# A decoder step with routed experts on one core: an ending with roots on POOL, the half tile stacked on 128 partitions, products of constants in the pause, and rows weighted one tile later

## The chip, the cores and the metric

The kernel runs on one core of one Trainium2 chip. A core has TensorE (PE), VectorE (DVE), ScalarE (ACT), GpSimd (POOL) and SyncE (SP, which here only issues transfers), each with its own instruction stream; they meet at semaphores. The metric is the device time of one execution in microseconds, the median of the runs.

## The reference

The program is one layer of a decoder trunk for 1024 prompt tokens and 64 sample tokens (8 sequences of 8), with a width D of 1024, all in float32. A mixer of three head groups comes first (spatial gating, short convolution, pooling), then cross attention to 256 memory tokens, then the routed experts, then a final norm. What matters here are the last parts:

```python
x = x + cross_attn(rmsnorm(x, g_x), mem_k, mem_v, w_xq, w_xo)
x = x + hier_moe(rmsnorm(x, g_ffn), w_rg, b_rg, w_re, b_re, w_e1, w_e3, w_e2)
...
y = rmsnorm(x, g_final)          # x * rsqrt(mean(x*x) + 1e-6) * g
# hier_moe: top-1 of 4 groups by g_logits, top-2 of its 8 experts by e_logits
top_w = softmax(top_v) * g_gate  # the two weights of a token
y_token = top_w[0] * expert_a(x) + top_w[1] * expert_b(x)
expert(x) = (silu(x @ w_e1) * (x @ w_e3)) @ w_e2     # 32 experts, inner width 256
```

## The kernel before

**Tiles.** The 1088 tokens make nine tiles: eight of 128 prompt tokens, and tile 8 with the 64 sample tokens, the half tile (`NT` = 9, `rows_of(t)` gives 128 or 64). Tokens lie on partitions, and X keeps the residual stream of all nine tiles in SBUF. Accuracy comes from splitting each factor of most products into a high and a low part (three products for one, `product`, L508 to L510); a product left plain is a float32 one by `mm_group` (L476), and the profile shows each plain product as two entries.

**The second half of attention's output product, with routing beside it.** `out_half(t, 1)` makes columns 512 to 1023 of W_xo for tile t on TensorE. In its middle `beside(t)` runs: `tx_sum(t - 1)` transposes the summed X of the tile before into two banks (T 3), which go to YT3, in halves, by a DVE copy (L2129) and an ACT copy (L1171); for t = 5 and 8 it also runs `ranks` and for t = 7 `slots(0)`. Behind the product comes `router(t - 1)`, 16 entries with 40 columns. On DVE the loop over t adds the product to X (`add_residual`, L1820), waits for the square root of the row's mean square from ACT, improves it by Newton (`rstd`, L1598 and L1586 to L1589), adds the bias to the logits of the tile before (`add_bias`, L2003), weights the rows of this tile by root and gain (`normed_rows`, L2090) and copies its transposes. SP stores the weighted rows to DRAM. After tiles 3, 6 and 8 DVE runs `route(b)` for the last three routed tiles (the two experts of each token), and after 4, 7 and 8 `place(b)` (the token's place in an expert's list). The half tile's rows are weighted by the gain (`weighted_rows`, L2099) and scaled by their root on ACT (L1474). From the lists POOL gathers 128 rows for each expert.

**The experts.** For each of 32 experts TensorE makes the up products, transposes the hidden rows and makes the down product into two banks; DVE and ACT split weights and rows. ACT copies the two output banks of an expert into YO (`y_left`), and POOL scatters its rows to `y_dram`, which has two rows for each token, N apart. Tokens beyond 128 for an expert are done in a loop of at most `SPILL` rounds behind the experts, under a condition: the number of rounds is read from `spx`, and is zero for these inputs.

**The ending.** POOL waits until all scatters have landed, increments `o_go`, reads the number of rounds (L2448), passes the condition and increments `s_moe`. All other engines wait for `o_go` and then read the number themselves. DVE makes nine pairs of diagonal matrices DG from the weights w1 and w2 (`diagonals`, L2298). SP loads the two expert rows of each token (Y12, 1 MB for a full tile, three loads under way), in the order of the tiles; then, behind all loads, it stores the results. For each tile and half TensorE makes diag(w1) @ rows1 + diag(w2) @ rows2 (two products of L476, banks 0 and 1 or 2 and 3). DVE adds each half to X (`combine`, L2306). ACT squares a tile with an accumulated sum (L1565) and takes roots for groups of tiles (L1568): `NORMS = [(0, 3), (3, 3), (6, 2), (8, 1)]`. DVE improves the roots of the group and multiplies each of its tiles by root and gain (`finish`, L2319 to L2323), after the add of tiles 3, 6, 8 and at the end. SP stores the tile (L1164).

The order on each engine is written out by hand, and every engine runs its own stream strictly in that order.

Of the kernel before, what the change touches and what calls it, by code (L numbers as in the profile page):

```python
# [77 lines left out]
def trunk_step(nc, i_, o_):  # L78
    ctx = ExitStack()
    with ctx:  # L80
# [176 lines left out]
        for e in range(1, NE):  # L257
# [25 lines left out]
            [v3(regW, 0, 2, D)]  # L283
# [3 lines left out]
        NORMS = [(0, 3), (3, 3), (6, 2), (8, 1)]  # L287
# [139 lines left out]
        o_go = sem("o_go")  # L427
# [17 lines left out]
        s_dia = sem("s_dia")  # L445
# [27 lines left out]
        def _(pe):  # L473
# [360 lines left out]
            def beside(t):  # L834

                if t > 0:
                    tx_sum(t - 1)
                if t in (5, 8):
                    ranks((t - 5) // 3)
                if t == 7:  # L840
                    slots(0)

            for t in range(NT):
                out_half(t, 1, lambda: beside(t))
                if t > 0:
                    router(t - 1)
# [90 lines left out]
            yy(NE - 1)  # L937

            pe.wait_ge(o_go, 1)
            n_spill = pe.value_load(spx[0:1, 16:17], min_val=0, max_val=SPILL)  # L940
            with pe.If(n_spill > 0):
                with pe.Fori(0, SPILL) as q:
                    pe.wait_ge(o_g, 16 * q + 16)
                    tx(0, o_tx)
                    pe.wait_ge(o_w, 16 * q + 16)
                    pe.wait_ge(o_xt, q + 1)
                    ab_plain(o_ab, B_AB[0])
                    pe.wait_ge(o_hid, q + 1)
                    th(0, o_th)
                    pe.wait_ge(o_ht, q + 1)  # L950
                    pe.wait_ge(o_yo, 2 * q + 1)
                    yy_plain(o_y)

            for t in range(NT):
                r = rows_of(t)
                pe.wait_ge(s_dia, t + 1)
                pe.wait_ge(s_xr[t % 3], 48 + 16 * (t // 3 + 1))
                for h in range(2):
                    b = 2 * (t % 2) + h
                    ps = take(("E", t, h), b)  # L960
                    mm_group(ps[0:r, :], [(DG[t][0:r, k, 0:r], Y12[t][0:r, k, 512 * h:512 * h + 512])
                                          for k in range(2)], full[b])
# [3 lines left out]
        def _(sp):  # L966
# [173 lines left out]
            sp.wait_ge(o_go, 1)  # L1140
            n_spill = sp.value_load(spx[0:1, 16:17], min_val=0, max_val=SPILL)
            with sp.If(n_spill > 0):
                with sp.Fori(0, SPILL) as q:
# [11 lines left out]
            for t in range(NT):  # L1155
                r = rows_of(t)
                if t >= 3:
                    sp.wait_ge(s_xr[t % 3], 48 + 16 * (t // 3))
                load(Y12[t][0:r], rows[P * t:P * t + r], s_xr[t % 3])
            for t in range(NT):  # L1160
                sp.wait_ge(s_fo, t + 1)
# [3 lines left out]
            sp.wait_ge(s_fst, 16 * NT)  # L1165
# [3 lines left out]
        def _(act):  # L1169
# [284 lines left out]
            for t in range(NT):  # L1454
# [12 lines left out]
                ps, sg = filled(act, ("T", 3, t, 1))  # L1467
                copy(YT3[t % 3][:, 4:8, 0:r], ps[:, :].rearrange("p (k n) -> p k n", k=4)[:, :, 0:r], sg)
# [78 lines left out]
            y_left(NE - 1)  # L1547
            act.wait_ge(o_go, 1)
            n_spill = act.value_load(spx[0:1, 16:17], min_val=0, max_val=SPILL)
            with act.If(n_spill > 0):  # L1550
                with act.Fori(0, SPILL) as q:
# [7 lines left out]
            for t0, n in NORMS:  # L1559
                for t in range(t0, t0 + n):  # L1560
                    r = rows_of(t)
                    act.wait_ge(s_fadd, t + 1)
                    if t > 0:
                        act.wait_ge(s_fsq, t)
                    nc.scalar.activation(junk[0:r, :], X[0:r, t, :], ACT.Square,  # L1565
                                         accum_out=stat[0:r, t:t + 1]).then_inc(s_fsq, 1)
                act.wait_ge(s_fsq, t0 + n)
                nc.scalar.activation(stat[0:r, 10 + t0:10 + t0 + n], stat[0:r, t0:t0 + n], ACT.Sqrt,  # L1568
                                     scale=1.0 / D, bias=small[0:r, 0:1]).then_inc(s_frt, 1)
# [3 lines left out]
        def _(dve):  # L1573
# [542 lines left out]
            for t in range(NT):  # L2116
                add_residual("O2", t, 1)
                r = rows_of(t)
                if t < NT - 1:
                    rstd(3, t)  # L2120
                    if t > 0:
                        add_bias(t - 1)
                    normed_rows(t)
                else:
                    weighted_rows(t)
                if t >= 3:
                    filled(dve, ("R", t - 3))
                ps, sg = filled(dve, ("T", 3, t, 0))
                nc.vector.tensor_copy(YT3[t % 3][:, 0:4, 0:r],  # L2129
                                      ps[:, :].rearrange("p (k n) -> p k n", k=4)[:, :, 0:r]).then_inc(sg, 1)  # L2130
                if t in (3, 6):
                    route(t // GT - 1)
                if t in (4, 7):
                    place(t // GT - 1)
            add_bias(NT - 2)
# [53 lines left out]
            def spill_columns():  # L2189
# [4 lines left out]
                link(ts_(spx[0:1, 32:48], rs[0:1, 16:32], float(NE), float(NPLACE - 1), ALU.add, ALU.min))  # L2194
# [88 lines left out]
            dve.wait_ge(o_go, 1)  # L2283
            n_spill = dve.value_load(spx[0:1, 16:17], min_val=0, max_val=SPILL)
            with dve.If(n_spill > 0):
                with dve.Fori(0, SPILL) as q:
# [8 lines left out]
            def diagonals(t):  # L2295
                r = rows_of(t)
                for k, w in ((0, w1), (1, w2)):
                    ins = ts_(DG[t][0:r, k, 0:r], ident[0:r, 0:r], w[0:r, t:t + 1], None, ALU.mult)  # L2298
                ins.then_inc(s_dia, 1)
# [14 lines left out]
            def finish(g):  # L2314
                t0, n = NORMS[g]
                r = rows_of(t0)
                dve.wait_ge(s_frt, g + 1)
                a, root, r0, tmp, out = (stat[0:r, c + t0:c + t0 + n] for c in (280, 10, 300, 310, 20))
                link(ts_(a, stat[0:r, t0:t0 + n], 1.0 / D, EPS, ALU.mult, ALU.add))  # L2319
                inv_root(a, root, r0, tmp, out)  # L2320
                for j in range(n):
                    x = X[0:r, t0 + j, :]
                    stt(x, x, out[:, j:j + 1], gfin[0:r, :], ALU.mult, ALU.mult).then_inc(s_fo, 1)  # L2323

            for t in range(NT):
                diagonals(t)
            dve.wait_ge(s_cst, 32)
            for t in range(NT):
                combine(t)
                if t in (3, 6, 8):  # L2330
                    finish({3: 0, 6: 1, 8: 2}[t])
            finish(3)
# [3 lines left out]
        def _(g):  # L2336
# [105 lines left out]
            rows_out(NE - 1)  # L2442
            for s in range(2):
# [4 lines left out]
            n_spill = g.value_load(spx[0:1, 16:17], min_val=0, max_val=SPILL)  # L2448
# [10 lines left out]
            g.sem_inc(s_moe, 1)  # L2459
            g.wait_ge(s_outs, 16 * 6)  # L2460
# [99 lines left out]
```

## Time and profile before

| | |
|---|---|
| median of 3 runs | 1086.43 us (1086.29 to 1087.43) |
| profiled execution | 1090.14 us, span 1088.3 us |
| mean granted TensorE clock | 0.975 |
| busy share of the span: PE, DVE, ACT, POOL | 95%, 60%, 49%, 16% |
| bytes moved | 203 MB, 187 GB/s over the span |

The span runs from the first instruction to the end of the last one, and all times of the rows below are from its start. A busy share is a mean over stages with quite different limits: the experts' stage (about 726 to 1034) is two sevenths of the span, and the ending (1034 to 1088.3) is one twentieth. A chain of waits is followed back from the last instruction; "POOLq" is POOL's sequencer, and "issue" time in which no wait shows. Matmuls overlap, so a group of entries ends with an overhang.

### The profile page before, as it was taken

How to read it: one execution, taken by the hardware profiler on the slowest of the kernel's cores; microseconds unless marked ns; L12 is line 12 of the kernel's file. 1: busy time of each engine (PE TensorE's matmuls, PEld its weight loads, DVE VectorE, ACT ScalarE, POOL GpSimd, SP SyncE). 2: the span in 40 equal slices, each digit the busy share in tenths (PEclk: the TensorE clock that was granted, in tenths of full speed). 3: DMA queues.
4: the chain of work that ended last, by engine and by line, in shares of the span. 5: the costliest groups of instructions: out<-in, count | busy, mean ns of one | idle time of the engine just before them, and what ended most of it. 6: DMA issues, size and time to landing. Idle time of an engine off the chain costs nothing. (4 is left out here: it accounts for less than half of the span.)

```text
span 1088.3 us, 14384 instructions
## 1 busy us (share of the span) xinstructions
PE 1033.0 (95%) x5381; PEld 861.6 (79%) x5381; DVE 651.6 (60%) x1209; ACT 535.2 (49%) x915; POOL 177.4 (16%) x135
## 2 busy tenths in 40 slices
PE   8999999999999999999999999959999999999966
PEld 6998998897887689998656878748888888888722
DVE  4526755245654740003754136779999999999537
ACT  6634433314221532114544012268999999999522
POOL 0003221100000022200002100013223466422100
PEclk9999999999999999999999999959999999999988
DMA  9601111225000652104562001269999999999185
GB/s 315 204 1 66 49 39 39 97 92 213 1 1 0 230 176 98 39 20 178 218 262 79 1 39 58 78 235 420 420 419 418 393 398 417 403 401 377 53 327 189
DMA packets 55036, 203.06 MB, mean 187 GB/s; under 512 B 10550, under 2 KB 19247, under 8 KB 41399
## 3 DMA queue, kind: packets, MB, share of 16 engines
q1 hardware_dynamic: 44183, 181.61, 44.1%
q0 software_dynamic: 10784, 20.52, 5.2%
q8 instruction: 44, 0.72, 0.3%
q14 instruction: 25, 0.20, 0.1%
HBM read 189.52 MB, written 28.36 MB: 200 GB/s over the span
## 5 line engine op out<-in xcount | busy, mean ns | idle before, releaser
L510 PE MATMUL bank<-regA_r,regW_r 128*128 128x352 f32 (+1 forms) x456 | 149.4, 328 | 0.0
L509 PE MATMUL bank<-regA_r,regW_r 128*128 128x352 f32 (+1 forms) x456 | 149.3, 327 | 0.0
L1483 ACT ACTIVATE regY_r<-expert_w 128x1024 fp32r<-128x1024 f32 x105 | 109.5, 1063 | 4.7 <-DMA expert_w<-in_we 3.0
L347 POOL TENSOR_TENSOR regW_r<-regW,regW_r 128x1024 fp32r<-128x1024 f32 x19 | 47.6, 2508 | 355.1 <-ACT regW_r L334 355.1
L508 PE MATMUL bank<-expert_w_r,regS_r 128*128 128x512 f32 x256 | 103.6, 405 | 1.4 <-DVE regS_r L2236 1.4
L1483 ACT ACTIVATE regW_r<-expert_w 128x1024 fp32r<-128x1024 f32 x87 | 90.8, 1062 | 5.3 <-PE bank L510 2.9
L2218 DVE TENSOR_TENSOR expert_w_r<-expert_w,regY_r 128x1024 fp32r<-128x1024 f32 x74 | 88.8, 1214 | 0.0
L508 PE MATMUL bank<-regY_r,regW_r 128*128 128x352 f32 (+1 forms) x264 | 88.0, 333 | 0.5 <-ACT regB L1171 0.5
L509 PEld LDWEIGHTS bank<-regA_r,regW_r 128*128 128x128 f32 x456 | 86.4, 190 | 0.4
L510 PEld LDWEIGHTS bank<-regA_r,regW_r 128*128 128x128 f32 x456 | 86.0, 189 | 0.0
L1180 ACT ACTIVATE regS<-regX 128x1024 f32<-128x1024 f32 (+1 forms) x17 | 18.0, 1059 | 123.4 <-DVE regX L1820 123.4
L510 PE MATMUL bank<-regW_r,regA_r 128*128 128x384 f32 (+3 forms) x216 | 76.4, 354 | 0.0
L2408 POOL DMA_INDIRECT regW<-normed_tokens,idx x32 | 41.9, 1309 | 206.8 <-DVE idx L2147 119.6
L1820 DVE TENSOR_TENSOR regX<-regX,bank 128x512 f32<-128x512 f32 (+1 forms) x36 | 24.0, 685 | 79.5 <-PE bank L510 71.8
L510 PE MATMUL bank<-regY_r,regA_r 128*128 128x512 f32 (+1 forms) x180 | 71.0, 394 | 0.0
L509 PE MATMUL bank<-regY_r,regB_r 128*128 128x512 f32 (+1 forms) x180 | 70.8, 393 | 0.0
L510 PE MATMUL bank<-regY_r,regS_r 128*128 128x512 f32 x180 | 70.4, 391 | 0.0
L1896 DVE TENSOR_REDUCE stat<-bank 128x2 f32<-128x512 f32 x16 | 11.0, 690 | 93.9 <-PE bank L679 93.9
L2218 DVE TENSOR_TENSOR expert_w_r<-expert_w,regW_r 128x1024 fp32r<-128x1024 f32 x54 | 64.5, 1214 | 0.0
L508 PE MATMUL bank<-regB_r,regW_r 128*128 128x352 f32 (+1 forms) x192 | 63.0, 328 | 0.0
L509 PE MATMUL bank<-regY_r,regS_r 128*128 128x512 f32 x148 | 57.8, 390 | 0.0
L508 PEld LDWEIGHTS bank<-expert_w_r,regS_r 128*128 128x128 f32 x256 | 48.6, 190 | 10.9 <-DVE regS_r L2236 1.8
(349 smaller groups left out, 2437.3 us busy)
## 6 DMA issues: line engine op xcount, KB each, us to landing
expert_w<-in_we SPq DMA_DIRECT2D x96, 1024.0 KB, 10.2
regY<-in_cache_mem_v SPq DMA_DIRECT2D x6, 1024.0 KB, 7.1
regW<-in_wbc SPq DMA_DIRECT2D x11, 512.0 KB, 3.5
regS<-in_x_prompt SPq DMA_DIRECT2D x8, 512.0 KB, 6.9
regX<-in_x_prompt SPq DMA_DIRECT2D x8, 512.0 KB, 6.5
regW<-in_wq SPq DMA_DIRECT2D x8, 512.0 KB, 3.6
regA<-in_kct SPq DMA_DIRECT2D x4, 1024.0 KB, 7.9
normed_tokens<-regS SPq DMA_DIRECT2D x8, 512.0 KB, 2.6
```

The costliest lines, as they stand in the source:

```text
L347: eng.tensor_tensor(lo, raw, hi.bitcast(F32), ALU.subtract).then_inc(w_lo[name], 1)
L508: nc.tensor.matmul(out, stays[0], moves[1], start=first, stop=False)
L509: nc.tensor.matmul(out, stays[1], moves[0], start=False, stop=False)
L510: ins = nc.tensor.matmul(out, stays[0], moves[0], start=False, stop=last)
L1180: nc.scalar.activation(dst[0:r, :], src[0:r], ACT.Square, accum_out=stat[0:r, c:c + 1]).then_inc(s_sq[s], 1)
L1483: nc.scalar.activation(part_hi[u % HI], part_raw[n % RAW], ACT.Copy).then_inc(m_wh, 1)
L1820: tt(x, x, ps[0:r, :], ALU.add).then_inc(sg, 1)
L1896: link(nc.vector.tensor_reduce(stat[:, 276:278], ps[:, :].rearrange("p (a m) -> p a m", a=2), axis=AX.X, op=ALU.max, negate=True))
L2218: tt(part_lo[n % RAW], part_raw[n % RAW], part_hi[u % HI].bitcast(F32), ALU.subtract).then_inc(m_ul, 1)
L2408: g.indirect_dma_start(out=XG[s], out_offset=None, in_=xn_dram, in_offset=bass.IndirectOffsetOnAxis(ap=ix[:, 0:1], axis=0), bounds_check=l ...
```

## The change

- Routing: DVE weights the rows of tile t - 1 behind the add of tile t and ahead of tile t's root; both transposed halves of tiles 0 to 7 are copied by ACT; `ranks` runs ahead of `out_half` of tiles 5 and 8 instead of in its middle.
- The last expert's output: ACT copies bank 0 and DVE copies bank 1.
- The number of spill rounds: all engines wait for a semaphore of its own, `o_spx`, which DVE increments during expert 26, and read it then. `o_go` is awaited only inside the condition.
- Products of constants: behind the last expert TensorE makes ten plain products of 512 columns from `ones` and `cst` into bank 7, whose result nobody reads.
- The half tile comes first in the ending. Its two rows for each token are stacked, the first on partitions 0 to 63 and the second on 64 to 127 (Y8, two loads of 64 rows), and the two diagonals are stacked alike (DG8, 128 x 64), so that one product per half makes the weighted sum.
- Norm: no groups; for each tile ACT squares (scale D ** -0.5), POOL makes the root in six dependent operations on a column (add eps, power -0.5, and one Newton step), and DVE multiplies by root and gain. This `finish` comes behind the next tile's add. The last tile is finished and stored in halves.

```diff
-        NORMS = [(0, 3), (3, 3), (6, 2), (8, 1)]
+        ORDER = [NT - 1, *range(NT - 1)]
+        DG8, Y8 = regS[:, 2 * P * NPT:2 * P * NPT + TS], regW[:, 0:D]
...
+                if t == 7:
+                    slots(0)
+
+            for t in range(NT):
                 if t in (5, 8):
                     ranks((t - 5) // 3)
-                if t == 7:
-                    slots(0)
-
-            for t in range(NT):
                 out_half(t, 1, lambda: beside(t))
...
             yy(NE - 1)
-
-            pe.wait_ge(o_go, 1)
+            pe.wait_ge(drained[7], uses[7])
+            for _ in range(10):
+                nc.tensor.matmul(bank[7][:, :], ones, cst[:, 0:512], start=True, stop=True)
+
+            pe.wait_ge(o_spx, 1)
             n_spill = pe.value_load(spx[0:1, 16:17], min_val=0, max_val=SPILL)
             with pe.If(n_spill > 0):
+                pe.wait_ge(o_go, 1)
...
+            for n, t in enumerate(ORDER):
+                pe.wait_ge(s_dg, NT + n + 1)
+                pe.wait_ge(s_xr[n % 3], 48 + 16 * (n // 3 + 1) + (16 if n % 3 == 0 else 0))
                 for h in range(2):
-                    b = 2 * (t % 2) + h
+                    b = 2 * (n % 2) + h
                     ps = take(("E", t, h), b)
+                    c = slice(512 * h, 512 * h + 512)
+                    mm_group(ps[0:rows_of(t), :],
+                             [(DG[t][:, k, :], Y12[t][:, k, c]) for k in range(2)] if n > 0 else [(DG8, Y8[:, c])],
+                             full[b])
...
+            for j in range(2):
+                load(Y8[TS * j:TS * j + TS, :], y_dram[N * j + SEQ:N * j + N, :], s_xr[0])
+            for n, t in enumerate(ORDER):
+                if n >= 3:
+                    sp.wait_ge(s_xr[n % 3], 48 + 16 * (n // 3) + (16 if n % 3 == 0 else 0))
+                if n > 0:
+                    load(Y12[t], rows[P * t:P * t + P], s_xr[n % 3])
...
+            t = ORDER[-1]
+            for h in range(2):
+                sp.wait_ge(s_fo, NT + h)
+                sp.dma_start(o_["y_prompt"][0, P * t:P * t + P, 512 * h:512 * h + 512],
+                             X[:, t, 512 * h:512 * h + 512]).then_inc(s_fst, 16)
...
-                ps, sg = filled(act, ("T", 3, t, 1))
-                copy(YT3[t % 3][:, 4:8, 0:r], ps[:, :].rearrange("p (k n) -> p k n", k=4)[:, :, 0:r], sg)
+                for q in range(0 if t < NT - 1 else 1, 2):
+                    ps, sg = filled(act, ("T", 3, t, q))
+                    copy(YT3[t % 3][:, 4 * q:4 * q + 4, 0:r],
+                         ps[:, :].rearrange("p (k n) -> p k n", k=4)[:, :, 0:r], sg)
...
-            y_left(NE - 1)
+            used(act, ("down", NE - 1, 1))
+            act.wait_ge(m_sc[(NE - 1) % 2], 16 * ((NE - 1) // 2))
+            y0((NE - 1) % 2, m_yo0)
...
-            for t in range(NT):
+            for t in range(NT - 1):
                 add_residual("O2", t, 1)
+                if t > 0:
+                    normed_rows(t - 1)
+                rstd(3, t)
+                if t > 0:
+                    add_bias(t - 1)
                 if t in (3, 6):
                     route(t // GT - 1)
                 if t in (4, 7):
                     place(t // GT - 1)
+            normed_rows(NT - 2)
+            add_residual("O2", NT - 1, 1)
+            weighted_rows(NT - 1)
...
+            def finish(n):
+                t = ORDER[n]
+                r = rows_of(t)
+                dve.wait_ge(s_frt, 6 * n + 7)
+                for c in ((slice(0, 512), slice(512, D)) if n == NT - 1 else (slice(0, D),)):
+                    x = X[0:r, t, c]
+                    stt(x, x, stat[0:r, 20 + n:21 + n], gfin[0:r, c], ALU.mult, ALU.mult).then_inc(s_fo, 1)
...
+            for n in range(NT):
+                combine(ORDER[n])
+                if n > 0:
+                    finish(n - 1)
+            finish(NT - 1)
...
+            g.wait_ge(o_spx, 1)
+            n_spill = g.value_load(spx[0:1, 16:17], min_val=0, max_val=SPILL)
             for s in range(2):
                 g.wait_ge(m_sc[s], 16 * (NE // 2))
             g.wait_ge(s_scat, 16 * 2 * NT)
 
             g.sem_inc(o_go, 1)
-            n_spill = g.value_load(spx[0:1, 16:17], min_val=0, max_val=SPILL)
...
+            g.memset(stat[:, 38:39], -0.5).then_inc(s_frt, 1)
+            for n in range(NT):
+                a, y, e, h = (stat[:, c + n:c + n + 1] for c in (300, 20, 280, 310))
+                g.wait_ge(s_fsq, n + 1)
+                g.tensor_scalar(a, stat[:, n:n + 1], EPS, None, ALU.add).then_inc(s_frt, 1)
+                g.wait_ge(s_frt, 6 * n + 2)
+                g.tensor_tensor(h, a, stat[:, 38:39], ALU.pow).then_inc(s_frt, 1)
+                g.wait_ge(s_frt, 6 * n + 3)
+                g.tensor_tensor(e, h, h, ALU.mult).then_inc(s_frt, 1)
+                g.wait_ge(s_frt, 6 * n + 4)
+                g.tensor_tensor(e, e, a, ALU.mult).then_inc(s_frt, 1)
+                g.wait_ge(s_frt, 6 * n + 5)
+                g.tensor_scalar(e, e, -0.5, 1.5, ALU.mult, ALU.add).then_inc(s_frt, 1)
+                g.wait_ge(s_frt, 6 * n + 6)
+                g.tensor_tensor(y, h, e, ALU.mult).then_inc(s_frt, 1)
```

## Rows read from the trace of the kernel before

**Rows 1.** Busy time of each engine by stretch; PEclk is the granted clock.

```profile
760.00:800.00 40.00, 39.94 (x196) 32.99 (x195) 37.59 (x53) 37.09 (x53) 10.57 (x9) 1.00 1.02 420
...
1033.84:1044.66 10.82, 0.00 (x1) 0.03 (x1) 3.54 (x18) 1.08 (x2) 0.97 (x1) 0.70 0.59 197
1044.66:1048.21 3.55, 3.55 (x5) 1.48 (x6) 0.00 (x0) 0.00 (x0) 0.00 (x0) 0.50 1.02 421
```

**Rows 2.** Chain of waits in the pause: start, duration, what.

```profile
1038.21 0.51 POOLq L2448
...
1039.04 0.06 POOLq L2449
...
1039.27 5.30 DMA regB<-expert_rows
```

**Rows 3.** Timeline (start, us, engine, line, operation): copies, loads and products.

```profile
703.30 0.68 DVE L2129 COPY regW<-bank 128x512 f32<-128x512 f32 x1
...
1033.88 1.08 ACT L1171 ACTIVATE regS<-bank 128x512 f32<-128x512 f32 x2 [3.57 <-PE bank L510]
...
1047.14 8.04 SPq L968 DMA_DIRECT2D regY<-expert_rows  x4
...
1060.36 13.90 PE L476 MATMUL bank<-regY,regS 128*128 128x512 f32 x32
...
1074.19 3.64 PE L476 MATMUL bank<-regW,regS 64*64 64x512 f32 x8
```

**Rows 4.** Chain of waits behind the products.

```profile
1076.48 1.21 DVE regX L2306 x2
...
1077.87 1.16 ACT regS L1565 x2
...
1079.64 0.18 DVE stat L1586
...
1083.74 1.28 DVE regX L2323
```

**Rows 5.** Timeline of POOL: its smallest operations and its first subtract.

```profile
0.23 0.10 POOL L2552 MEMSET const-float32-0.0<- 128x1 f32 x1 [0.23 <-issue]
...
1.63 0.28 POOL L2346 IOTA pay<- 128x36 int32 x1
...
57.12 2.39 POOL L347 TENSOR_TENSOR regW_r<-regW,regW_r 128x1024 fp32r<-128x1024 f32 x1 [54.98 <-ACT regW_r L334]
```

**Rows 6.** Groups of the page: busy us, mean ns, idle before.

```profile
L347 POOL TENSOR_TENSOR regW_r<-regW,regW_r 128x1024 fp32r<-128x1024 f32 x19 | 47.6, 2508 | 355.1 <-ACT regW_r L334 355.1
...
L2218 DVE TENSOR_TENSOR expert_w_r<-expert_w,regY_r 128x1024 fp32r<-128x1024 f32 x74 | 88.8, 1214 | 0.0
```

**Rows 7.** Timeline of DVE at the end of routing; idle before in brackets.

```profile
692.90 0.69 DVE L2129 COPY regW<-bank 128x512 f32<-128x512 f32 x1 [0.72 <-PE bank L485]
...
698.35 0.69 DVE L1820 TENSOR_TENSOR regX<-regX,bank 128x512 f32<-128x512 f32 x1
700.59 0.15 DVE L1598 TENSOR_SCALAR stat<-stat 128x1 f32<-128x1 f32 x1 [1.54 <-ACT stat L1183]
...
701.97 0.75 DVE L2090 SCALAR_TENSOR_TENSOR regS<-regX,stat,wst 128x512 f32<-128x512 f32 x1 [0.16 <-DVE lgm L2003]
...
706.21 0.67 DVE L1820 TENSOR_TENSOR regX<-regX,bank 64x512 f32<-64x512 f32 x1
```

**Rows 8.** Timeline of TensorE at the end of routing.

```profile
695.83 1.87 PE L476 MATMUL bank<-wrt,regW 128*128 128x40 f32 x16
...
704.14 1.88 PE L476 MATMUL bank<-wrt,regW 128*128 128x40 f32 x16
706.98 0.97 PE L485 MATMUL bank<-cst,regX 64*128 64x64 f32 x8 [0.97 <-issue]
708.72 1.93 PE L476 MATMUL bank<-wrt,regW 128*64 128x40 f32 x16 [0.76 <-DVE regW L2129]
```

**Rows 9.** Waits of TensorE, 636 to 706: total us, times, longest.

```profile
PE bank L476 <- DVE regW L2129: 0.6, 2, 0.3
```

More of the change, by code:

```diff
@@ L426, in trunk_step @@
         m_yo1 = sem("m_yo1")
-        o_go = sem("o_go")
+        o_go, o_spx = sem("o_go"), sem("o_spx")
         o_w = sem("o_w")
@@ L843, in _ @@
             for t in range(NT):
+                if t in (5, 8):
+                    ranks((t - 5) // 3)
                 out_half(t, 1, lambda: beside(t))
@@ L1154, in _ @@
             rows = y_dram.rearrange("(k n) d -> n k d", k=2)
-            for t in range(NT):
[L1156 to L1161, printed above, removed]
+            for j in range(2):
[5 more added lines that the diff above has]
+                    load(Y12[t], rows[P * t:P * t + P], s_xr[n % 3])
+            for n, t in enumerate(ORDER[:-1]):
+                sp.wait_ge(s_fo, n + 1)
                 dst = o_["y_prompt"][0, P * t:P * t + P, :] if t < NPT else \
@@ L1558, in _ @@
                     y0(0, o_yo)
[L1559 to L1569, printed above, removed]
+            for n, t in enumerate(ORDER):
+                r = rows_of(t)
+                act.wait_ge(s_fadd, n + 1)
+                if n > 0:
+                    act.wait_ge(s_fsq, n)
+                nc.scalar.activation(junk[0:r, :], X[0:r, t, :], ACT.Square, scale=D ** -0.5,
+                                     accum_out=stat[0:r, n:n + 1]).then_inc(s_fsq, 1)
         @block.vector
@@ L2295, in diagonals @@
             def diagonals(t):
[L2296 to L2299, printed above, removed]
+                if t == NT - 1:
+                    link(nc.vector.tensor_copy(stat[TS:P, 39:40], w2[0:TS, t:t + 1]))
+                    ts_(DG8[0:TS, :], ident[0:TS, 0:TS], w1[0:TS, t:t + 1], None, ALU.mult)
+                    ins = ts_(DG8[TS:P, :], ident[TS:P, TS:P], stat[TS:P, 39:40], None, ALU.mult)
+                else:
+                    for k, w in ((0, w1), (1, w2)):
+                        ins = ts_(DG[t][:, k, :], ident, w[:, t:t + 1], None, ALU.mult)
+                ins.then_inc(s_dg, 1)
             def combine(t):
@@ L2312, in combine @@
                         nc.vector.sem_inc(s_fadd, 1)
[L2314 to L2325, printed above, removed]
+            def finish(n):
+                t = ORDER[n]
+                r = rows_of(t)
+                dve.wait_ge(s_frt, 6 * n + 7)
+                for c in ((slice(0, 512), slice(512, D)) if n == NT - 1 else (slice(0, D),)):
+                    x = X[0:r, t, c]
+                    stt(x, x, stat[0:r, 20 + n:21 + n], gfin[0:r, c], ALU.mult, ALU.mult).then_inc(s_fo, 1)
+            link(nc.vector.memset(stat[:, 0:1], 1.0))
+            for t in ORDER:
                 diagonals(t)
             dve.wait_ge(s_cst, 32)
[L2328 to L2332, printed above, removed]
+            for n in range(NT):
+                combine(ORDER[n])
+                if n > 0:
+                    finish(n - 1)
+            finish(NT - 1)
         @block.gpsimd
```

45 lines of the change are left out of this document (17 added, 28 removed).

## The prediction

> **What bounds the kernel now.** I read the page first, then busy time by stage, the chain of waits, and the timelines of the places that the change touches. Through the experts TensorE is busy 39.94 of 40 us at the full granted clock [rows 1]: nothing changes there, so the stage keeps its length and moves with its start. It starts when routing has given the gather its list. Behind it come three pieces: a pause of 10.8 us without a matmul, while the last scatter lands, a go-ahead is given and the first rows load; the nine products, 1044.66 to 1077.83 (1074.19 + 3.64), 33.17 us; and 10.5 us of norm, weighting and store to the span's end at 1088.3 [rows 1 to 4]. So four places are priced: pause, products, tail, end of routing. All times are of the profiled execution, 1090.14 us with a span of 1088.3; the median of the runs is 1086.43, 3.71 lower, and I take savings over unchanged.
>
> **The pause.** The last output copy is two ACT copies in a row, 1.08 us; halved between ACT and DVE it ends with the slower one. A DVE copy of 128x512 out of PSUM takes 0.68 [rows 3], so 1033.88 + 0.68 against 1034.96: 0.4 saved. The go-ahead: with the scatter landed at 1038.21, POOL needs until 1039.27 to read the number of spilled tiles and release SP [rows 2]. The read now stands ahead of the wait; left are an increment, the branch and s_moe, for which I leave 0.25 (from L2449 at 1039.04 to 1039.27): 0.8 saved, bounds 0 (something else holds SP) and 1.0. SP issues its first load at 1039.27 - 1.2 = 1038.05. It issues ten loads instead of nine, the half tile's two of 256 KB first. The first load of 1 MB took 5.30 us; SP keeps three under way, and its fifth went out at the second's landing, 1047.14, 2.57 behind the first's [rows 2, 3]: 2.57 us per MB behind a fixed 2.7. So the half tile lands at 1038.05 + 4.0 = 1042.1 and the first full one at 1038.05 + 6.6 = 1044.65, no later than now: the half tile rides free in the wait. Full tiles then land every 2.57 us against 3.43 of use, and SP's stores stand behind all loads as before.
>
> **The products.** At full clock a tile is 3.43 us: 32 entries in 13.90 us, less the last one's overhang of 0.17, by 4 [rows 3]. Nine are 30.9. The other 2.3 are the half clock of the first 3.55 us (granted 0.50, half of it lost, 1.8) [rows 1] and small gaps. The half tile costs 3.64 today although it has 64 rows; stacked on 128 partitions it is one product per half instead of two, 1.7, and done at about 1044, before the full tile lands. The ten products of constants are two and a half tiles of such work (a tile has four), 8.6 us: from 1033.9 to 1042.5, 0.4 past the half tile's landing, which the wait for the full tile absorbs. If TensorE reads its register only behind them, about 0.7 more by POOL's read [rows 2], the half tile ends at 1044.9: 0.2 lost. I take the clock to stay at 1.00 over the gaps of under 1 us that are left; bounds: all kept, or the 1.8 lost again. TensorE ends at 1044.65 + 8 x 3.43 + 0.17 = 1072.2 against 1077.83: **5.6 saved.**
>
> **The roots and the tail.** POOL's six dependent 128x1 operations are not in the trace. Lower bound: its 128x1 memset, 0.10 [rows 5], so 0.6 in all. Upper: a 128x1024 subtract, 2.5 [rows 6], so 15. The nearest rows are the small ones; an iota over 36 columns takes 0.28 [rows 5]. I take 0.3 each with its hand-over, 1.8. The Trainium skill, GPSIMD Engine Reference, section 3 (Performance versus the Vector engine), has GpSimd about twice as slow as VectorE elementwise; the trace agrees for a large tile, 2508 ns against 1214 for the same subtract [rows 6]. By twice DVE's 0.18 for such a step [rows 4] the chain would be 2.2 and the end 0.4 later.
> For a middle tile the chain is covered, since its root is wanted only when DVE has added the next tile. DVE spends two adds of 0.6 to 0.7 and a weighting of 1.28 on a tile [rows 4], 2.7 of 3.43. It goes add(n), add(n+1), weight(n), add(n+2): two tiles per square with hand-over 1.44, chain c, weighting 1.28 and adds 1.43, so a period of (4.15 + c)/2, which passes 3.43 from c = 2.7 on.
> Behind the last product: add and hand-over 0.74, square with its accumulator 1.35 (0.18 to reach ACT, 1.16 there), POOL 1.9, two halves of the weighting 1.4, and from DVE's end to the span's end 3.3 as now (1085.02 to 1088.3) [rows 4]; both last stores are 256 KB, and the first half's goes 0.7 ahead, about what 256 KB take at 2.57 per MB. That makes 8.7, today it is 10.5: **1.8 saved.** The square root's table load leaves ACT too, off the path.
>
> **The end of routing.** DVE waits 1.54 us for each tile's root (idle before L1598) and then weights its rows, 1.42 for two of 0.75 that overlap; with the previous tile's rows weighted first, they fill the wait [rows 7]. The copy of 0.69, with up to 0.72 of waiting for it, goes to ACT, which does little else here. So route(1), from 693.5 to 698.35, starts 2.8 earlier (1.42 + 0.72 + 0.69) and is done at 695.5, before TensorE has tile 7's product (695.83, where its router starts [rows 8]). place(1), 2.2 us (703.98 to 706.21) [rows 3, 7], is then done at about 701.5 and the rows of tile 7 at 703. Today the second half of O2 of tile 8 is ready when TensorE takes its router at 704.14, but DVE adds it at 706.21, behind place(1) [rows 7, 8]. In the new order the add meets its product at once, and TensorE goes from the router (704.14 + 1.88, less 0.2 of overhang) straight to the transposes: 1.1 ahead of 706.98. DVE's copy, which stood behind the weighted rows, starts at their end, 0.3 more; and TensorE's two waits on DVE's copies, 0.6, vanish [rows 8, 9]. The last router, at 708.72, would start at about 706.8: **1.9 saved**, bounds 0 (another wait takes over) and 2.3. The rank products now stand ahead of the half tile product instead of in its middle, 2 us earlier; route() is done 2 us before them. Without that cover all of TensorE would wait there. SP's store of the last normed rows, the gathers and the weight loads behind them hang on the same chain and shift along; only the first two weight loads hang on TensorE alone.
>
> Sum: 1.9 + 5.6 + 1.8 = 9.3. Span 1079.0, median 1086.43 - 9.3 = **1077.1 us**.
>
> **Rivals.**
> A, the 1.9 of routing is lost: not the list but the first weights and rows hold the experts' start. For it: the first two weight loads hardly move, and the others come with the store of rows. Against it: their splits stand before the gather in time, and TensorE needs rows and transposes first. 1079.0; chance 0.12.
> B, the products of constants don't do what they are for: the clock falls in spite of them, or they run late and hold up the half tile. 1.8 lost, 1078.9; chance 0.08.
> C, POOL stalls once, at its first power. TensorE has banks for two tiles ahead of DVE, so it stops only when the first roots are over 5 us late, and DVE wins back 0.7 a tile: a stall of 6, an assumed length, costs about 1.5: 1078.6. The first subtract of the trace, at 57.12, took 2.39, no more than the mean of all 19 [rows 5, 6], which speaks against it. The Trainium skill, GPSIMD Engine Reference, section 2.1 (Instruction dispatch), gives about 6 us for the first call of a freshly loaded kernel; that first subtract shows none. Chance 0.06.
> D, slower than before: each power and its five followers are slow and POOL bounds the ending. From c = 4.15 on POOL alone is the period, and the 9.3 are used up when 8 x (c - 3.43) + (c - 1.8) = 9.3, at c = 4.3, 0.7 an operation. At 1 us each (c = 6) 8 x 2.57 + 4.2 = 24.8 are added: 1101.9. For it: the upper bound lies beyond, and nothing in the trace is like a power. Against it: every small POOL row. Chance 0.05.
> The forecast has the other 0.69.
>
> **How the numbers follow.** Likeliest 1077.1, its own range 1075.5 to 1079. With A, B and C one at a time, the register read (0.2) and twice my price for POOL's steps (1.8): 1075 to 1081.2. A run tells from no change about 0.2%, 2.2 us. Faster by more holds in the forecast, A, B and C, less 0.02 for what they may add up to: 0.93. D gives slower 0.04 and no change 0.01: same 0.03.
>
> **What would show it.** Right: the last router near 706.8 and the first gather 1.9 earlier, with the experts as long as before; SP's first load of rows 4.2 us behind the last expert product instead of 5.4; no granted clock of 0.50 behind it and 3.43 a tile from the first; POOL's six steps within 2 us; under 9 us from the last product to the span's end. Wrong: a POOL chain over 2.7 us with DVE waiting on it, a first full tile more than 6.7 us behind SP's first load, or last transposes in routing that still follow a late add.

## The result

| | before | after |
|---|---|---|
| median of 19 runs each | 1087.43 us (1085.09 to 1090.92) | 1083.56 us (1080.61 to 1086.07) |
| ratio, 95% interval | | 0.9956 (0.9947 to 0.9966), 4.8 us faster |
| profiled execution, span | 1090.14, 1088.3 us | 1082.34, 1080.5 us |
| mean granted clock | 0.975 | 0.983 |

A ratio rests on all runs of both kernels, and a "us faster" here and below is that ratio times the median before; the two medians alone are 3.9 us apart. The forecast was a saving of 9.3 us from 1086.43, 1077.1 with a range of 1075.0 to 1081.2. The change is faster, by about half of that, and the time lies outside the range (by 2.4 us, of which 1.0 is the higher median of the kernel before in these runs). 2.2 us of the difference between the two profiled spans arose before any changed line: the first changed add stands at 638.61 in the one and at 636.45 in the other, and between 634.8 and 638.6 over all profiles. So spans are compared below by stage, each from its own start.

The clock and the busy time of the profile after, by stretch (columns as in [rows 1]):

```profile
702.00:704.00 2.00, 1.42 (x17) 1.26 (x16) 1.55 (x5) 1.42 (x4) 0.00 (x0) 1.00 1.04 289
704.00:706.00 2.00, 1.78 (x22) 1.61 (x21) 1.53 (x12) 1.01 (x1) 0.00 (x0) 1.00 0.94 393
...
1027.55:1036.00 8.45, 8.45 (x21) 3.45 (x19) 4.75 (x21) 0.60 (x1) 1.17 (x2) 1.00 0.49 145
1036.00:1040.38 4.38, 2.04 (x5) 0.49 (x5) 1.36 (x2) 0.49 (x1) 0.00 (x0) 1.00 0.94 340
1040.38:1048.00 7.62, 7.62 (x18) 3.50 (x19) 3.73 (x5) 1.81 (x4) 2.98 (x12) 1.00 1.03 416
```

The half clock behind the experts [rows 1] is gone: 1.00 in every stretch shown. Where [rows 1] had 10.82 us without a matmul, the constants now fill 8.45.

TensorE's timeline answers to [rows 3, 8]: the last two routers (L476, 40 columns) with the transposes between them, then constants, half tile and full tiles.

```profile
700.80 1.87 PE L476 MATMUL bank<-wrt,regW 128*128 128x40 f32 x16
702.60 0.71 PE L485 MATMUL bank<-cst,regX 64*128 64x64 f32 x8
703.89 1.10 PE L476 MATMUL bank<-wrt,regW 128*64 128x40 f32 x16 [0.58 <-DVE regW L2146]
...
1027.39 8.74 PE L940 MATMUL bank<-cst 128*128 128x512 f32 x20
1037.08 1.90 PE L476 MATMUL bank<-regW,regS 128*64 128x512 f32 x4 [0.94 <-issue]
1040.38 13.97 PE L476 MATMUL bank<-regB,regS 128*128 128x512 f32 x32 [1.40 <-issue]
```

The transposes follow router 7 at once, the late add is gone, and the last router takes 1.10 us instead of 1.93, at a granted clock of 1.00 instead of 0.50. This part of the gain does not come every time: with the same routing code it takes 1.58 in e3, 1.79 in e11 and 1.90 in e5, where the clock falls beside it. The full tiles start at 1040.38.

The chain of waits behind the last product (start, duration, what) answers to [rows 4]:

```profile
1068.13 0.70 DVE regX L2328
...
1069.00 1.06 ACT regS L1582
...
1070.24 0.23 POOL stat L2487
...
1070.55 0.58 POOL stat L2489
...
1072.01 0.20 POOL stat L2497
...
1072.24 0.75 DVE regX L2342
1072.99 0.66 DVEq L80
```

Up to here the tail is as forecast: POOL's six steps take 1070.24 to 1072.21, 1.97 us. DVE is done at 1073.65 (its two halves take 1.41 from 1072.24). But the span ends at 1080.5, 6.9 us later, where 3.3 had been expected. The instructions of L80, the end of the program on each engine (engine, operation, shortest/median/longest ns, first and last start), tell why:

```profile
L80 PEldq DRAIN  x1: 6070/6070/6070, 1062.1 to 1062.1; - x1
L80 ACTq DRAIN  x1: 1177/1177/1177, 1069.0 to 1069.0; - x1
L80 POOLq COMPARE_BRANCH  x1: 38/38/38, 1072.0 to 1072.0; - x1
L80 POOLq DRAIN  x1: 8033/8033/8033, 1072.2 to 1072.2; - x1
L80 DVEq DRAIN  x1: 1451/1451/1451, 1072.3 to 1072.3; - x1
L80 SPq COMPARE_BRANCH  x1: 38/38/38, 1075.7 to 1075.7; - x1
L80 SPq DRAIN  x1: 7/7/7, 1075.9 to 1075.9; - x1
```

SP has seen the last store land at 1075.7 and could leave at 1075.9. The drains of DVE, ACT and the weight loader end about when the last operation of that engine is over (1073.75, 1070.2 and 1068.2, with DVE's last weighting over at 1073.65 and the last matmul at 1068.09). POOL's is different: its last operation ends at 1072.21, and its drain runs from 1072.2 for 8.03 us, to 1080.2. All engines meet behind it. The waits of SP after (us in total, times, longest) hold the same 4.5 us:

```profile
SPq L80 <- PEq L80: 4.5, 1, 4.5
...
SPq L80 <- DMA out_y_prompt<-regX: 1.7, 1, 1.7
```

The wait is put down to TensorE, which had long been done; the list of L80 shows POOL's drain. In the kernel before, the same instruction took as long, in nobody's way:

```profile
L80 POOLq DRAIN  x1: 7992/7992/7992, 1039.5 to 1039.5; - x1
...
L80 SPq COMPARE_BRANCH  x1: 38/38/38, 1088.0 to 1088.0; - x1
```

There POOL had left the program at 1039.5, behind the last scatter. The change gave POOL the last root, and so moved 8 us that had been hidden onto the path.

### The profile page after: what moved, and what is told of

It is laid out like the page before. It is cut to its first block, busy times and chain, and to the rows that moved or that the text cites. A ratio compares the mean times of both kernels' runs of the same rounds, so it can differ in the third digit from the quotient of the medians.

```text
span 1080.5 us, 14449 instructions
## 1 busy us (share of the span) xinstructions
PE 1034.5 (96%) x5397; PEld 862.2 (80%) x5397; DVE 645.3 (60%) x1185; ACT 536.7 (50%) x917; POOL 191.2 (18%) x190
## 4 chain that ended last, share of the span: by engine, by line
PE 73%; DVE 6%; ACT 1%; issue 1%; DMA 1%; POOL 0%; DVEq 0%; ACTq 0%; POOLq 0%
PE bank L508 18%; PE bank L510 18%; PE bank L509 18%; PE bank L476 7%; PE bank L485 3%; PE bank L679 3%; PE bank L860 2%; DVE expert_w_r L2232 2%; DVE expert_w_r L2238 1%; PE bank L940 1%; PE bank L730 1%; PE bank L750 1%; PE bank L651 1%; PE bank L888 1%; DMA regY<-in_wvx 1%
## 5 line engine op out<-in xcount | busy, mean ns | idle before, releaser
L2433 POOL DMA_INDIRECT expert_rows<-regS,idx x32 | 38.0, 1186 | 111.8 <-ACT regS L1184 108.3
```

Of the source, the lines that this page charges most:

```text
L2433: g.indirect_dma_start(out=y_dram, out_offset=bass.IndirectOffsetOnAxis(ap=ix[:, 1:2], axis=0), in_=YO[s], in_offset=None, bounds_check=la ...
```

## The experiments

The ending of each profile, in us. The pause is the end of the last expert product to SP's first load of rows, then that load to TensorE's last end, that end to the span's end, and the sum. In e1 and e9 to e12 the profile lacks the last record of the expert product, and its end is taken as 0.04 ahead of the copies of its banks, as in after. Each row is one profile.

| kernel | pause | loads and products | tail | sum |
|---|---|---|---|---|
| before | 5.43 | 38.56 | 10.47 | 54.5 |
| after | 4.98 | 35.57 | 12.40 | 53.0 |
| e1 roots of two tiles off POOL | 5.08 | 35.09 | 7.97 | 48.1 |
| e2 before, POOL leaves late | 5.43 | 38.35 | 15.56 | 59.3 |
| e3 read ahead of the scatter | 5.13 | 35.84 | 12.34 | 53.3 |
| e4 no constants | 5.09 | 36.12 | 12.40 | 53.6 |
| e5 diagonals late | 5.04 | 36.36 | 12.37 | 53.8 |
| e6 gain behind one full tile's rows | 4.20 | 36.93 | 12.36 | 53.5 |
| e7 routing alone | 5.43 | 38.61 | 10.50 | 54.5 |
| e8 ending alone | 4.40 | 36.35 | 12.33 | 53.1 |
| e9 e1, gain behind two full tiles' rows | 4.20 | 36.13 | 8.22 | 48.6 |
| e10 e1, half tile last | 5.08 | 34.81 | 8.98 | 48.9 |
| e11 root of one tile off POOL | 4.99 | 35.66 | 8.90 | 49.6 |
| e12 e10, gain behind two full tiles' rows | 4.20 | 35.03 | 9.01 | 48.2 |

**The tail, e1, e2 and e11.** e1 leaves POOL the roots of the first seven tiles in the order; those of the last two are ACT's square root and five small operations of DVE.

```diff
-                dve.wait_ge(s_frt, 6 * n + 7)
+                if n < NT - 2:
+                    dve.wait_ge(s_frt, 6 * n + 7)
+                else:
+                    dve.wait_ge(s_last, n - (NT - 2) + 2)
+                    link(ts_(a, stat[0:r, n:n + 1], EPS, None, ALU.add))
+                    inv_root(a, root, r0, tmp, out)
...
-            for n in range(NT):          # POOL
+            for n in range(NT - 2):
```

> The changed kernel, but POOL makes the roots of the first seven tiles only; those of the last two come from a square root on ACT (its table loaded ahead) and five short steps on DVE. Theory (POOL's drain): in the changed kernel POOL ends its last step at 1072.2 and its drain at the end of the program takes 8.0 us, so that it and no longer the stores set the end at 1080.5. With POOL done about 6.8 us earlier, the stores set the end again: 8.0 to 8.4 us from the last product to the span's end instead of 12.4, 4.2 us faster. Rival (the two half stores, or the meeting of the engines at the end, cost this): the 12.4 stay, less 0.5 for the shorter chain.

Measured: 1077.73 us against 1088.45 for the kernel before, ratio 0.9914 (0.9894 to 0.9934), 9.4 us faster than before (7.2 to 11.5) where after is 4.8 (3.7 to 5.8). The list of L80 for e1:

```profile
L80 POOLq DRAIN  x1: 8035/8035/8035, 1065.2 to 1065.2; - x1
...
L80 SPq COMPARE_BRANCH  x1: 38/38/38, 1075.5 to 1075.5; - x1
```

POOL's drain is over at 1073.2, ahead of the last store, and the tail falls from 12.40 to 7.97. The other roots have no part in this: DVE starts the last halves 4.10 us behind the last product in e1 (1067.93 to 1072.03) and 4.14 in after. With the drain taken away, after's span would end at 1076.1 (SP's branch at 1075.7 and the 0.4 that e1 has behind it), a tail of 8.0. So the 4.4 us are the drain.

e2 is the kernel before with one wait, so that POOL leaves when DVE has weighted all tiles:

```diff
+            g.wait_ge(s_fo, NT)
             g.wait_ge(s_outs, 16 * 6)
```

> The kernel before with one wait more: POOL, which has nothing left to do, waits for the last of DVE's weightings before it leaves. Theory (the drain costs POOL 8.0 us whenever it leaves, whatever it did): DVE ends 3.3 us ahead of the span's end there, POOL leaves then and drains for 8.0, so the span grows by about 4.9 us. Rival (the drain is long because POOL arrives early and waits for others in it, as for the transfers under way, or only behind steps that it computed): no change, or under 1 us.

Measured: 1092.77 us, ratio 1.0040 (1.0027 to 1.0054), 4.4 us slower. The list of L80 for e2:

```profile
L80 POOLq DRAIN  x1: 7992/7992/7992, 1081.1 to 1081.1; - x1
L80 SPq COMPARE_BRANCH  x1: 38/38/38, 1083.9 to 1083.9; - x1
...
L80 DVEq EVENT_SEMAPHORE  x1: 21/21/21, 1089.3 to 1089.3; - x1
```

A POOL that did nothing but wait, for some 45 us, still drains 7.99 us. The tail is 15.56 instead of 10.47, 5.1 longer. The drain does not come from the small operations of the roots.

e11 is e1 with one tile's root taken from POOL and not two:

```diff
-            for n in range(NT - 2):      # POOL
+            for n in range(NT - 1):
```

> e1 with one tile's root made by ACT and DVE and not two, so POOL leaves the program one tile later. Theory (a fixed 8.0 us between POOL's last instruction and the end of its drain): POOL's drain starts about 3.5 us later than in e1 (1068.7 against 1065.2 on e1's scale), ends at 1076.7 where the last store lands at 1075.5, and the span ends 0.8 to 1.3 us later than e1's; ratio to before 0.992 to 0.993. Rival (the drain ends a fixed time behind the last engine or waits for the rest): the same as e1 within 0.2 us, or as after.

Measured: 1080.23 us, ratio 0.9931 (0.9907 to 0.9956). The list of L80 for e11:

```profile
L80 POOLq DRAIN  x1: 8035/8035/8035, 1070.2 to 1070.2; - x1
...
L80 SPq DRAIN  x1: 7/7/7, 1076.5 to 1076.5; - x1
L80 DVEq EVENT_SEMAPHORE  x1: 21/21/21, 1078.4 to 1078.4; - x1
```

POOL is done at 1078.2, 1.7 behind SP; the tail is 0.9 longer than e1's. The end moves with POOL's last instruction, as a fixed 8 us behind it.

**The two halves of the change, e7 and e8.** e7 is the kernel before with the hunks of routing (the rows weighted one tile later, the copies by ACT, `ranks` ahead), e8 is after without them. Of the routing hunks, the core:

```diff
# in e7 added to before, in e8 taken out of after
                 add_residual("O2", t, 1)
+                if t > 0:
+                    normed_rows(t - 1)
                 rstd(3, t)
...
-                normed_rows(t)
```

> The kernel before with the routing part of the change alone: the rank products ahead of the half, both copies on ACT, rows weighted behind the next add. The changed kernel's profile has the first gather 3.5 us earlier, counted from the stage's first add (79.75 against 83.23). Theory (this gain is carried through the experts unchanged): 3.3 to 3.6 us faster, ratio 0.997. Rival (the ending or the experts' transfers take it back): within 1 us of the kernel before.

> The change without its routing part. Theory (POOL's drain eats most of the ending's gain): 1.3 to 1.6 us faster than before, ratio 0.9986; from the last expert product to the span's end 53.0 us as in the changed kernel. Rival (the parts need each other): further from 1.5 than 1 us.

Measured: e7 1085.18 us, ratio 0.9972 (0.9961 to 0.9983), 3.0 us faster (1.8 to 4.2); e8 1087.1 us, ratio 0.9986 (0.9972 to 1.0000), 1.5 us (0 to 3.0). 3.0 and 1.5 add up to 4.5, where the whole change has 4.8. The two intervals overlap, but the profiles say the same. From the first changed add to the first gather they have 83.2 (before), 82.8 (e2 and e8, which have its routing), 79.8 (e7 and after), and 80.2 to 80.5 in the three profiles with a slow last router; the ending has 54.5 before and 53.1 in e8. So routing brought 2.2 to 3.5 us, and the whole ending 1.4.

**The pause, e3 to e6, and e9.** After's pause is 0.45 shorter than before, not the 1.2 that were forecast. Timeline of POOL after: the last two scatters and the first instruction behind the wait for them.

```profile
1024.51 0.97 POOL L2433 DMA_INDIRECT expert_rows<-regS,idx  x1 [7.45 <-ACT regS L1184]
1029.04 0.97 POOL L2433 DMA_INDIRECT expert_rows<-regS,idx  x1 [3.56 <-DVE regS L2299]
1032.62 0.20 POOL L2483 MEMSET stat<- 128x1 f32 x1 [2.60 <-DMA expert_rows<-regS,idx]
```

From the last scatter's start to its landing are 3.21 us, where the kernel before needs 2.49 (1035.72 to 1038.21, the start of the chain's piece in [rows 2]). The go-ahead behind the landing is as short as forecast, 0.28. Four neighbours of the scatter were moved, one at a time: POOL's read of the register (e3, put ahead of the scatter's issue), the constants (e4, left out), the diagonals on DVE (e5, made behind `o_go`), and the load of the final gain, 512 KB, which SP issues 1.45 us ahead of the scatter (e6).

```diff
# e3
+            n_spill = g.value_load(spx[0:1, 16:17], min_val=0, max_val=SPILL)
             rows_out(NE - 1)
# e4
-            for _ in range(10):
-                nc.tensor.matmul(bank[7][:, :], ones, cst[:, 0:512], start=True, stop=True)
# e5
             link(nc.vector.memset(stat[:, 0:1], 1.0))
+            dve.wait_ge(o_go, 1)
             for t in ORDER:
# e6 (in e9 the test is n == 2)
             used(sp, ("down", NE - 1, 1))
-            load(gfin, i_["gfin"], s_cst)
...
                     load(Y12[t], rows[P * t:P * t + P], s_xr[n % 3])
+                if n == 1:
+                    load(gfin, i_["gfin"], s_cst)
```

> The changed kernel with POOL's read of the number of spill rounds ahead of the issue of the last scatter instead of behind it. Theory (the read on POOL holds up the descriptors of the scatter that has just been issued: 3.21 us from its issue to its landing against 2.49 before): 2.5 again, SP's first load of rows 4.3 us behind the last expert product instead of 5.0, 0.7 faster. Rival (the scatter landed late by chance): 3.2 and 5.0 stay.

> The changed kernel without the ten products of constants. Theory: the clock falls in the pause, about 4 us behind the last product, and the first products run at 0.50; the half tile takes 3.4 instead of 1.9 but hides in the wait for the first full tile, which then still starts at half clock: TensorE ends 0.5 to 1.5 us later, from the first load's issue, than the 35.6 of the changed kernel. Rival (the constants hold the loads up or delay the half tile): no difference, or earlier.

> The changed kernel with DVE's diagonals held until the last scatter has landed, as in the kernel before (there they ran from 1039.32, in the changed kernel from 1029.1, beside the last scatter). Theory (DVE's work beside it slows the scatter, 3.2 us from issue to landing against 2.5): 2.5 again, and SP's first load of rows 4.3 us behind the last expert product instead of 5.0. Rival (something else, as the load of the final gain that is under way): 3.2 and 5.0 stay.

> The changed kernel with SP's load of the final gain (512 KB, issued just behind the last expert product) moved behind the first full tile's rows. Theory (the scatter waits behind this load): 2.5 us from the scatter's issue to its landing, SP's first load 4.3 us behind the last product. Rival (DVE's diagonals): 3.2 and 5.0 stay. Either way the third tile's rows come 1.3 us later, which has cover.

Measured, by single times: 1081.8, 1083.22, 1084.11 and 1083.65 us, all within the runs of after (1080.61 to 1086.07), so the traces must tell. From the scatter's start to SP's first load: after 3.49, e3 3.64, e4 3.60, e5 3.55, e6 2.71 (e1, e10 and e11, with the gain's load where after has it: 3.50 to 3.60). Timeline of SP in e6, from the pause on, with the scatter at 1029.70:

```profile
1032.41 1.10 SPq L973 DMA_DIRECT2D regW<-expert_rows  x2
1033.55 0.59 SPq L973 DMA_DIRECT2D regB<-expert_rows  x1
1034.19 0.46 SPq L973 DMA_DIRECT2D regA<-in_gfin  x1
1034.69 6.82 SPq L973 DMA_DIRECT2D regB<-expert_rows  x3
```

Only moving the gain's load brings the scatter home earlier, by 0.8. In e9 and e12 it does so again, 2.71 both times. Two things do not fit a plain "the load costs 0.8": e8 has the load 1.46 ahead of the scatter and needs 2.91, and the kernel before has it 1.85 ahead (1033.87 and 1035.72) and lands in 2.49, about as fast as e6 with no such load (2.71 less 0.28). So the cost hangs on how near the two stand, and on something more that stays open. In e6 the gain came back elsewhere: with this load behind the first full tile's, that tile's products start 8.82 behind the first load, later than in any other profile (7.25 to 8.65 with the half tile first), DVE waits for the gain until 1042.44, and TensorE ends 36.9 us behind the first load instead of 35.6. How much of this is the load and how much the spread of one profile is not shown.

e4 also prices the constants. Its timeline of TensorE:

```profile
1037.24 3.65 PE L476 MATMUL bank<-regW,regS 128*64 128x512 f32 x4 [9.65 <-issue]
1040.82 9.52 PE L476 MATMUL bank<-regB,regS 128*128 128x512 f32 x21
```

Without them the half tile runs at the half clock (0.50 from 1037.24 to 1040.82), 3.65 instead of 1.90, but mostly in time that was a wait for the full tile anyway: that tile starts 8.14 behind the first load, in e3 with the constants 8.13. TensorE ends 36.12 behind the first load instead of 35.57: 0.5 us, within what nearly the same code varies by (35.1 to 36.4 in after, e1, e3, e5, e8 and e11).

e9 is e1 with the gain behind two full tiles' loads:

> e1 with one edit: the load of the final gain (512 KB) is issued behind the third load of expert rows and not ahead of them in the pause. Theory (in the pause this load shares the queues with the last scatter, which then lands 3.2 us after its issue and not 2.5): the first load of rows comes 2.7 to 2.9 us behind the scatter's issue (e1: 3.6), and, since TensorE and not the transfers sets the pace from the second full tile on, all that follows moves with it: 0.5 to 0.8 us faster than e1, ratio to before about 0.9907. Rival (its bytes are in the way wherever they go, as e6 suggests, where it stood behind one full tile's rows): the first full tile or the second starts later by what the scatter gained, and the time is that of e1 within 0.2 us.

Measured: 1079.55 us, ratio 0.9924 (0.9908 to 0.9940). The pause is 4.20, so 0.9 shorter than e1's, and the products take 1.0 longer. The waits of DVE in e9 (us in total, times, longest):

```profile
DVE regX L2333 <- DMA regA<-in_gfin: 9.5, 1, 9.5
DVE regX L2353 <- POOL stat L2508: 1.9, 1, 1.9
```

The theory's first half held (the first load 2.71 behind the scatter's start), its second did not. The rival was right that the gain would be given back, and wrong about where: the first full tile starts no later (7.25 behind the first load, in e1 7.38). But DVE waits for the gain ahead of its first add, and that wait now ends last, at 1042.28, where the half tile's products had started at 1035.95, and TensorE then stood 0.94 us for a bank (1043.11).

**The place of the half tile, e10 and e12.** e10 is e1 with the half tile, stacked as before, behind the full ones; e12 adds the gain behind two full tiles' loads.

```diff
-        ORDER = [NT - 1, *range(NT - 1)]
+        ORDER = [*range(NT)]
...
# e12, behind the loads of n
+                if n == 1:
+                    load(gfin, i_["gfin"], s_cst)
```

> e1 with the half tile, stacked as before, at the end of the order and not at its start. Theory (two loads of 64 partitions ahead of the first full tile put its landing back by about 2 us, as much as the half tile's products take, so the half tile does not ride free): the first full tile's products start 5.3 to 5.7 us after the first load's issue (e1: 7.4), TensorE ends 34.8 to 35.2 us after it (e1: 35.1), and behind the last product the store is smaller; 0 to 0.6 us faster than e1. Rival (the prediction's reading, the half tile at the start fills time in which nothing else can run): 1.0 to 1.9 us slower than e1.

> e10 with the edit of e9 (the final gain loaded behind two full tiles' rows, the half tile last). If both theories hold, their gains add: 0.7 to 1.2 us faster than e1, ratio about 0.990. If only one holds, as that one.

Measured: e10 1078.33 us, 0.9920 (0.9901 to 0.9939); e12 1079.5 us, 0.9920 (0.9903 to 0.9937): neither can be told from e1 by time. The timeline of SP and TensorE in e10:

```profile
1031.51 5.54 SPq L974 DMA_DIRECT2D regB<-expert_rows  x4
...
1036.76 13.97 PE L477 MATMUL bank<-regB,regS 128*128 128x512 f32 x32 [1.75 <-issue]
...
1064.39 1.93 PE L477 MATMUL bank<-regW,regS 128*64 128x512 f32 x4
```

And the loads of SP in after, the half tile's two and the full ones:

```profile
1032.53 1.10 SPq L973 DMA_DIRECT2D regW<-expert_rows  x2
1033.68 6.99 SPq L973 DMA_DIRECT2D regB<-expert_rows  x4
```

The first full tile's products start 5.25 behind the first load, in e1 7.38: the half tile's two loads put them back by 2.1 us, a little more than its products take (1.90). Of this, 1.15 is SP's own time to issue the two loads (1032.53 to 1033.68 in after, the same in e1), and the rest comes behind the issue. TensorE ends 34.8 behind the first load instead of 35.1, a difference within the spread above. But the tail is 1.0 longer: DVE, which weights tile 7 behind the half tile's add, starts its last halves 4.92 us behind the last product, where e1 has 4.10. Neither expectation had this: the half tile in front costs TensorE at most a little, and saves 1.0 behind it. In e12 the parts add as expected in the trace (4.20 and 35.0), 0.6 better than e10 in sum, though the run times show none of it.

## Why the prediction was half right

1. **The tail: the step that failed.** It put "from DVE's end to the span's end 3.3 as now". Under those 3.3 stood the store alone; POOL's drain was not among the prices, although the change moves POOL's last instruction from 1039.5 to behind the last root. The 3.3 were 6.9, and the tail 12.4 where 8.7 was forecast, 1.9 longer than before instead of 1.8 shorter. Without the drain it would be 8.0, as worked out under e1. These 4.4 us are as much as the whole miss (4.8 and 4.4 are 9.2, and e1 measured 9.4), but only because the other errors, below, cancel. No rival named it; C and D looked for trouble in POOL's operations, which took what they should. The Trainium skill, VectorE: DVE Perf Modes, "The DRAIN you can't avoid", has the drains at a program's ends at about 12 ns on all engines. SP's last one is 7 ns, but POOL's is 7.99 to 8.04 us in all 14 profiles; here the measurement decides.
2. **POOL's chain:** forecast 1.8 with its hand-overs (0.3 a step), measured 1.97. The power took 0.57, each other step 0.19 to 0.23, a hand-over 0.07. The sum was right and its parts were not alike. DVE never waited for a middle tile's root, and no power stalled: the nine average 570 ns, so rival C is out. By the ratio of the Trainium skill, GPSIMD Engine Reference, section 3, an estimate of the chain is 2.2. From start to start a small step is 0.27 here against DVE's 0.19, a factor of 1.4 and not two, and only the power stands out.
3. **The pause:** 1.2 forecast, 0.45 measured. The shorter copy (0.4) and the read ahead of the wait (0.8) did what was said; the scatter, issued 0.4 nearer to the gain's load, took 0.7 longer to land. That this load has to do with it is shown by e6, e9 and e12; e8 and the kernel before show that it is not the load alone.
4. **The products:** forecast 5.6 less the pause's 1.2, so 4.4; measured 3.0 (38.56 to 35.57). The half tile was to ride free, with the first full tile at 6.6 behind the first load. It came at 7.85, and at best at 7.25 with the half tile first (e9); 5.25 with it last (e10). The term that was too small is the half tile's loads, 1.3 in the forecast; they cost 2.1 between e1 and e10 and 1.8 between e9 and e12, of which 1.15 is the issue of two more loads by SP, which the sum left out. After's own 7.85 is 2.6 above e10. This is the sign that was named as wrong, "a first full tile more than 6.7 us behind SP's first load".
5. **The clock:** behind the experts it stayed at 1.00, as said, but the constants are worth at most about 0.5 and not 1.8, since the half tile in front would have borne the half clock mostly in time that was waiting (e4). Rival B's price was too high for the same reason.
6. **Routing:** forecast 1.9, measured 3.5 in the profiles and 3.0 by e7's runs. Router 7 to router 8 is 3.09 us instead of 4.58, as forecast (1.4). Ahead of it, 1.2 came and not 0.6: TensorE gains 0.6 at each of the two waits of [rows 9], whose rows show 0.3 each. The rest, 0.8, had not been seen: the clock stays up (1.00 instead of 0.50) and the last router takes 1.10 instead of 1.93. That is so in eight of the eleven profiles with the new routing; in e3, e5 and e11 the router still takes 1.58 to 1.90. With the old routing e2 and e8 have 1.47 and 1.51, so a part of this 0.8 is what this one profile of the kernel before had lost.

By the profiles, the forecast had 1.6 too little in routing and 0.7 too little in the tail without the drain, and 2.2 too much in pause and products. That these cancel is luck; what was left is the drain. The sign was right and each piece but the tail did get shorter, and some terms had the size that was forecast: the chain of roots, the copy and the read in the pause, router 7 to router 8.

## What to carry to other kernels

Before an engine is given work at the end of a program, look at what its stream still has to do behind its last instruction, and when it stands there now: on POOL this is 8 us, hidden as long as it leaves 8 us ahead of the others, so the last roots belong on ACT and DVE (e1, 9.4 us faster than before; e9, e10 and e12, which change it further, can't be told from it by time). A transfer that is moved away from one place may be awaited in another: the gain's load cost 0.8 beside the scatter, and in e9 as much with DVE waiting for it. A small load put ahead of a large one also costs the time to issue it (0.55 us each here). And what a short product costs depends on whether it stands in a wait: the half clock on the half tile was nearly free (e4).

## What the runs showed of the hardware

- POOL's drain at the end of the program: 7.99 to 8.04 us behind its last instruction, whether POOL had been waiting (e2), had just computed (after), or was done over 40 us ahead of the others (before). What POOL does in it is not shown.
- A power on POOL, 128x1: 0.57 us; a multiply or an add of that size 0.19 to 0.23 with 0.07 from one to the next. The groups of POOL in after's ending (busy us, mean ns, idle before):

```profile
L2489 POOL TENSOR_TENSOR stat<-stat 128x1 f32<-128x1 f32 x9 | 5.1, 570 | 0.7
...
L2491 POOL TENSOR_TENSOR stat<-stat 128x1 f32<-128x1 f32 x9 | 1.7, 193 | 0.7
```

- The same last scatter lands 2.4 to 2.5 us after its start with no 512 KB load near it (e6, e9, e12) or with one issued 1.85 us ahead (before). With one 1.45 us ahead it takes 3.2 in after, and in e8 2.6.
- Two loads of 64 rows ahead of a full tile's put its products back by 1.8 (e9 against e12) to 2.1 us (e1 against e10); 1.15 of it is their issue.
- Left open: why the first full tile's products start 7.38, 7.85, 7.96, 8.13 and 8.64 us behind the first load in kernels nearly alike up to there (e1, after, e11, e3, e8), why e8's scatter was hardly slowed, and why the clock falls beside the last router in some profiles and not in others.
